# A two-layer decoder step on eight cores: the first layer's wide phases in plain float32, the older tokens in quarters of the array

## The chip, the cores and the metric

The program runs on all 8 cores of one Trainium2 chip, four cores on each of its two dies. The metric is the device time of the slowest core, in microseconds (us); the kernel before takes 693.59 us (median of three runs, 692.7 to 694.92). TensorE multiplies a stationary operand (loaded by LDWEIGHTS) with a moving one and writes to PSUM; VectorE (DVE), ScalarE (ACT) and GpSimd (POOL) do the elementwise work; SyncE (SP) issues the DMAs.

## The reference

One inference step of a decoder trunk of two layers, for 256 prompt tokens and 8 x 8 sample tokens, all in float32. Per layer:

```python
h = h + 0.5 * rmsnorm(swiglu(rmsnorm(h), w_f1_gate, w_f1_up, w_f1_down))   # d_ff 2816
z = rmsnorm(h) @ w_in                    # pool 512, short conv 3 x 512, conv module 2 x 512, gates 3 x 1024
ya = causal pooling, windows 2/4/8/16    # looks 15 tokens back
yb = bg * conv3(cg * v)                  # looks 2 tokens back
yc = silu(layernorm(conv31(ga * sigmoid(gg))))        # looks 30 tokens back
m = sum over branches of sigmoid(gate) * (branch @ w_out)
h = h + rmsnorm(m @ w_o)
h = h + 0.5 * rmsnorm(swiglu(rmsnorm(h), w_f2_gate, w_f2_up, w_f2_down))
h = h + rmsnorm((p @ w_ple_proj) * sigmoid(rmsnorm(h) @ w_ple_gate))
```

It returns the normed h and, per layer, the last 15, 2 and 30 inputs of the three branches (the states).

## The kernel before

**Tokens.** Every core computes 64 main tokens (cores 0 to 6 of the prompt, overlapping; core 7 the samples). The convolution of the first layer looks 30 tokens back, so in the first layer each core also carries 30 halo tokens through the first feed-forward net and through the inputs of the three branches. These are the wide phases (`f1_up`, `f1_dn`, `glu`, `short`, `pool`), with 94 tokens; all others have 64 (narrow).

**The stream.** All weights are read once, as 210 chunks of 128 x 2048 float32 (1 MB, four blocks of 128 x 512) in the order in which they are used. SP issues them (L452), at most four in flight (`FLIGHT`), into a ring `raw` of 10 slots; once the wide phases are over, six slots of `more` join it, in the place of `w_hi` and `w_lo`. A slot is free again when its chunk was multiplied (`chunk_done`, L451), or in a wide phase when it was split (`lo_ready`, L449).

**Wide phases (43 chunks).** The weights are split: ACT writes a rounded copy `w_hi` (L680), DVE the remainder `w_lo` (L867), and the tokens are split likewise into `xa`. TensorE then does three passes per block in the format float32r, hi x hi, hi x lo and lo x hi, with 94 stationary columns (L519 to L521). The 94 x 512 result goes through ACT (`z`), four transposes (L536) and DVE back to a layout with the features on the partitions.

**Narrow phases (167 chunks).** Plain float32 with 64 stationary columns: a bank pair of 2 x 512 outputs is computed by two blocks that stand in columns 0 to 63 and 64 to 127 of the array (`tile` 0 and 1, L514). A plain float32 matmul is two records of the profile, one in float32r is one.

**Posts.** After a block of the network (`ENDS`) comes a chain over ACT, TensorE, DVE and POOL that norms, adds to h and makes the next input; TensorE repeats small matmuls meanwhile (`keep_warm`, L561). The post of the first wide phase is `wide_post`, since h has 94 tokens there; `h_to_tokens` (L580) then turns h for the narrow part.

**States.** At step 18 of each mixer ACT copies the states to `hist` (L829) and issues the DMA that writes them (L831, 752 KB), in the middle of the stream. The next layer's `hist` is read after that write has landed.

Every engine's order is written out by hand, as a loop over the chunks c; what an engine does between two chunks is set by the steps in `Job` and by the constants of the mixer.

Of the kernel before, what the change touches and what calls it, by code (L numbers as in the profile page):

```python
# [22 lines left out]
F32R = mybir.dt.float32r  # L23
# [4 lines left out]
P = 128  # L28
# [7 lines left out]
MAIN, HALO = NSEQ * SLEN, CH  # L36
# [3 lines left out]
BANK = 512  # L40
# [3 lines left out]
WIDE_FIRST = [("f1_up", 2 * DFF // BANK, DT), ("f1_dn", D // BANK, FT), ("glu", 2, DT), ("short", 2, DT), ("bg", 1, DT),  # L44
              ("pool", 1, DT)]
PAIR_FIRST = [("f1_up", UPS, DT), ("f1_dn", 1, FT), ("glu", 1, DT), ("short", 1, DT), ("plbg", 1, DT)]
# [4 lines left out]
WIDE_PHASES = ("f1_up", "f1_dn", "glu", "short", "pool")  # L51
SCALED = {"f1_up": 0, "glu": 1, "short": 1, "pool": 1, "bg": 1, "plbg": 1, "gate1": 1, "gate0": 1, "gate2": 1, "f2_up": 2, "pg": 3}
# [10 lines left out]


Job = namedtuple("Job", "L ph i kt kind beg end evict turn use")
Block = namedtuple("Block", "q k tile start stop")
# [5 lines left out]
def kind_of(L, ph, i):  # L72
    if L == 0 and ph in WIDE_PHASES:
        return "wide"
    if ph == "bg":
        return "fold"
    return "half" if ph.endswith("_up") and i == UPS - 1 else "pair"


def plan():  # L80
# [8 lines left out]
    for L in range(DEPTH):  # L89
        for ph, count, kt in (PAIR_FIRST if L else WIDE_FIRST) + REST:  # L90
            beg, end = {}, {}
            kinds = [kind_of(L, ph, i) for i in range(count)]
            if kinds[0] in ("wide", "fold"):
                early = kt - BLOCKS if ph.endswith("dn") else 0
                order = [(i, k, None) for k in range(early) for i in range(count)] + \
                        [(i, k, None) for i in range(count) for k in range(early, kt)]
            else:
                ks = BY_PARTS if kt == DT else range(kt)
                order = [(i, k, tile) for i in range(count) for k in ks for tile in ((0, 1) if kinds[i] == "pair" else (None,))]
            first, last = {}, {}  # L100
            for i, k, tile in order:
                first.setdefault(i, k)
                last[i] = k
            for i, k, tile in order:
                beg.setdefault(i, len(chunks))
                end[i] = len(chunks)
                add(Block(len(jobs) + i, k, tile, k == first[i], k == last[i]))
            for i in range(count):
# [3 lines left out]
                elif ph in OUTS:  # L112
                    steps = [end[i]] * 3
                jobs.append(Job(L, ph, i, kt, kinds[i], beg[i], end[i], *steps))
# [7 lines left out]
WIDE_JOBS = [q for q, j in enumerate(JOBS) if j.kind == "wide"]  # L122

TURNED = {q: n for n, q in enumerate(q for q, j in enumerate(JOBS) if j.kind in ("wide", "fold", "half") or
                                     j.ph in ("f1_up", "f2_up", "glu", "short", "plbg"))}
# [3 lines left out]
SWI = {q: n for n, q in enumerate(q for q in WIDE_JOBS if JOBS[q].ph in SWIGLU)}  # L129
# [4 lines left out]

NARROW = {e: n for n, e in enumerate(e for e in ENDS.values() if e != (0, 0))}
# [8 lines left out]
def _gain_at(n):  # L144

    if n < GBUF:
        return 48 + 4 * n
# [4 lines left out]
H0_AT = _END_OF[0, 0] + 2  # L152
# [3 lines left out]
def _bank_uses():  # L156

    uses = []
    for c in range(NCHUNK):
        if c in ENDS and ENDS[c] in NARROW and ENDS[c] != (DEPTH - 1, 3):  # L160
            uses.append(("x", *NEXT[ENDS[c]]))
        if c in MIXED:
            uses.append(("m", MIXED[c]))
        if c == H0_AT:
            uses.append(("h0",))
        if c in GAIN_AT:
            uses.append(("gain", GAIN_AT[c]))
    return {u: n for n, u in enumerate(uses)}
# [4 lines left out]
XN = {NEXT[e]: n for e, n in NARROW.items()}  # L173

RING, HOLD, LEAD, PIECES, FILL = 10, 3, 2, 1, 3
# [4 lines left out]
WARM = dict(squares=4, rms=4, x=10)  # L180
# [1156 lines left out]
```

## Time and profile before

| | |
|---|---|
| median of 3 runs | 693.59 us (692.7 to 694.92) |
| the profiled execution | 699.88 us, span of its slowest core (core 3) 698.3 us |
| spans of cores 0 to 3 | 694.3, 694.5, 695.1, 698.3 us; granted TensorE clock 0.80 to 0.82 |
| spans of cores 4 to 7 | 689.9, 690.3, 688.4, 690.2 us; granted clock 0.96 to 0.97 |
| busy, core 3 | PE 603.7 us, DVE 198.3, ACT 158.6, POOL 75.4 |
| DMA, core 3 | 225.47 MB, mean 323 GB/s |

The profile is of one execution, and a little slower than the runs that were timed. The page shows the slowest core; busy time of TensorE is the time in which a matmul was under way, not its peak. The granted clock is TensorE's, in shares of 2.4 GHz.

### The profile page before, as it was taken

The page shows a single profiled execution, that of the slowest core. Times are in us where ns is not written, and L with a number is a line of the kernel's source. Part 1 is how long each engine was busy: PE and PEld are TensorE (multiplying, and loading weights), DVE is VectorE, ACT ScalarE, POOL GpSimd, SP SyncE. Part 2 cuts the span into 40 slices and gives each one's busy share as a digit, 9 for nine tenths or more (in the row PEclk, how much of TensorE's full clock was granted, in tenths as well). Part 3 has the DMA queues.
Part 4 walks back from the last instruction along what each step waited for, and adds up shares of the span by engine and source line. Part 5 has one row for each costly group of instructions (what it writes and reads, how often), then busy time and mean ns, then how long its engine had stood idle before and what let it go on. Part 6 is the DMA issues. An engine that isn't in the chain of part 4 may idle for free.

```text
span 698.3 us, 7596 instructions; the slowest of 8 cores (688.4 to 698.3 us)
## 1 busy us (share of the span) xinstructions
PE 603.7 (86%) x2429; PEld 271.7 (39%) x2429; DVE 198.3 (28%) x314; ACT 158.6 (23%) x213; POOL 75.4 (11%) x105
## 2 busy tenths in 40 slices
PE   2999999999999899887889876798878798887775
PEld 1677766866433333231343231232232232223233
DVE  3788877646631200000110000011621110000012
ACT  3777766355210101100011100011210001001001
POOL 0100000103850000000000000003750000000000
PEclk9988888678888888888878886888877788888887
DMA  8999999997999999999999999999999999999970
GB/s 258 342 343 342 331 329 338 342 340 244 314 338 321 341 337 345 344 330 343 341 337 344 339 340 333 336 344 340 344 328 320 340 339 335 335 334 336 343 272 15
DMA packets 31750, 225.47 MB, mean 323 GB/s; under 512 B 3536, under 2 KB 3664, under 8 KB 4832
## 3 DMA queue, kind: packets, MB, share of 16 engines
q1 hardware_dynamic: 31424, 223.45, 95.3%
q10 hardware_dynamic: 288, 1.54, 0.5%
q8 instruction: 21, 0.34, 0.2%
q14 instruction: 17, 0.14, 0.1%
HBM read 223.17 MB, written 1.80 MB: 322 GB/s over the span
## 4 chain that ended last, share of the span: by engine, by line
DMA 84%; PE 11%; issue 1%; DVE 1%; ACT 1%; SPq 1%; POOL 0%; POOLq 0%; ACTq 0%; DVEq 0%
DMA raw<-in_stream 66%; DMA more<-in_stream 18%; PE ps L519 2%; PE ps L521 2%; PE ps L520 2%; PE ps L514 2%; PE ps L561 1%; PE ps L547 1%; PE ps L503 1%; DVE w_lo L867 0%; POOL rms L1105 0%; ACT w_hi L680 0%; PE ps L536 0%; SPq L452 0%; DVE ht L992 0%
## 5 line engine op out<-in xcount | busy, mean ns | idle before, releaser
L514 PE MATMUL ps<-raw,xb 128*64 128x512 f32 x528 | 149.7, 709 | 16.2 <-DMA raw<-in_stream 13.1
L867 DVE TENSOR_TENSOR w_lo<-raw,w_hi 128x2048 fp32r<-128x2048 f32 (+2 forms) x71 | 102.8, 1453 | 37.2 <-ACT w_hi L680 36.9
L514 PE MATMUL ps<-more,xb 128*64 128x512 f32 x304 | 86.6, 706 | 13.5 <-DMA more<-in_stream 11.2
L680 ACT ACTIVATE w_hi<-raw 128x2048 fp32r<-128x2048 f32 (+1 forms) x44 | 82.4, 1876 | 50.7 <-DMA raw<-in_stream 31.6
L514 PEld LDWEIGHTS ps<-raw,xb 128*64 128x64 f32 x528 | 40.7, 154 | 104.4 <-issue 104.1
L1105 POOL TENSOR_TENSOR rms<-var,minus_half 128x1 f32<-128x1 f32 (+2 forms) x20 | 14.8, 743 | 560.9 <-DVE var L930 560.9
L519 PE MATMUL ps<-w_hi,xa 128*94 128x512 f32 x128 | 57.6, 450 | 13.1 <-DVE w_lo L867 13.0
L514 PE MATMUL ps<-raw,mid_main 128*64 128x512 f32 x168 | 50.4, 730 | 16.7 <-DMA raw<-in_stream 16.7
L886 DVE TENSOR_TENSOR gs<-ps,sig 128x256 f32<-128x256 f32 (+2 forms) x29 | 11.1, 383 | 179.8 <-ACT sig L728 178.9
L521 PE MATMUL ps<-w_lo,xa 128*94 128x512 f32 x128 | 56.3, 440 | 0.0
L520 PE MATMUL ps<-w_hi,xa 128*94 128x512 f32 x128 | 56.2, 439 | 0.0
L514 PEld LDWEIGHTS ps<-more,xb 128*64 128x64 f32 x304 | 23.5, 154 | 65.6 <-issue 65.4
L700 ACT ACTIVATE z<-ps,rms 128x512 f32<-128x512 f32 (+2 forms) x38 | 25.2, 664 | 101.9 <-PE ps L514 75.8
L1132 POOL TENSOR_TENSOR prod<-cseg,pars 128x496 f32<-128x496 f32 x32 | 37.1, 1186 | 10.4 <-DVE cc L1020 10.0
L514 PE MATMUL ps<-more,mid_main 128*64 128x512 f32 x96 | 28.0, 707 | 9.5 <-DMA more<-in_stream 9.5
L981 DVE TENSOR_TENSOR fg<-ps,gain 128x512 f32<-128x512 f32 x5 | 3.5, 691 | 114.1 <-ACT xm L766 114.1
L514 PEld LDWEIGHTS ps<-raw,mid_main 128*64 128x64 f32 x168 | 13.8, 158 | 50.9 <-issue 50.9
L519 PEld LDWEIGHTS ps<-w_hi,xa 128*94 128x94 f32 x128 | 24.0, 188 | 23.4 <-issue 14.4
L728 ACT ACTIVATE sig<-ps 128x256 f32<-128x256 f32 (+2 forms) x35 | 12.0, 344 | 84.9 <-PE ps L538 84.9
L561 PE MATMUL ps<-ident 128*128 128x128 f32 x148 | 27.8, 350 | 4.0 <-DVE part L974 4.0
L561 PEld LDWEIGHTS ps<-ident 128*128 128x128 f32 x148 | 24.4, 251 | 11.0 <-issue 11.0
L521 PEld LDWEIGHTS ps<-w_lo,xa 128*94 128x94 f32 x128 | 23.8, 186 | 10.5
(136 smaller groups left out, 476.9 us busy)
## 6 DMA issues: line engine op xcount, KB each, us to landing
raw<-in_stream SPq DMA_DIRECT2D x150, 1024.0 KB, 12.4
more<-in_stream SPq DMA_DIRECT2D x60, 1024.0 KB, 12.3
hist<-in_hist SPq DMA_DIRECT2D x2, 752.0 KB, 13.9
out_states<-hist ACTq DMA_DIRECT2D x2, 752.0 KB, 11.9
pw<-in_pool_w SPq DMA_DIRECT2D x2, 256.0 KB, 14.7
h<-in_x SPq DMA_DIRECT2D x1, 376.0 KB, 3.4
pars<-in_par SPq DMA_DIRECT2D x1, 348.5 KB, 4.6
out_y<-fg SPq DMA_DIRECT2D x1, 256.0 KB, 2.0
```

Source lines behind the costliest of these rows:

```text
L514: mm = pe.matmul(out, s, chunk(c, cols), start=b.start, stop=b.stop, skip_group_check=True)
L519: pe.matmul(out, s[:, 0:WIDE], hi, start=b.start, stop=False, skip_group_check=True)
L520: pe.matmul(out, s[:, WIDE:2 * WIDE], hi, start=False, stop=False, skip_group_check=True)
L521: mm = pe.matmul(out, s[:, 0:WIDE], lo, start=False, stop=b.stop, skip_group_check=True)
L561: pe.matmul(acc(q, slice(0, P), slice(0, P)), ident[:, :], ident[:, :], start=True, stop=True, skip_group_check=True)
L680: act.activation(w_hi[:, s % HOLD, cols], chunk(c, cols), ACT.Copy).then_inc(hi_ready, 2 // parts)
L700: act.activation(z[rows, n % 2, cols], acc(q, rows, cols), ACT.Copy, scale=scale).then_inc(z_ready, 1)
L728: act.activation(parts(sig, q), src, f).then_inc(sig_ready, 1)
L867: dve.tensor_tensor(w_lo[:, s % HOLD, cols], chunk(SPLIT[s], cols), w_hi[:, s % HOLD, cols].bitcast(F32), ALU.subtract).then_inc(lo_ready, ...
L886: a = step(dve.tensor_tensor(g, gate, parts(sig, q), ALU.mult))
L1105: pool.tensor_tensor(rms[0:rows, r:r + 1], var[0:rows, r:r + 1], minus_half[0:rows, :], ALU.pow).then_inc(rms_ready, 1)
L1132: pool.tensor_tensor(prod[:, n % 2, :].rearrange("p (s r k) -> p s r k", r=SLEN, k=CK), src, w, ALU.mult).then_inc(prod_ready, 1)
```

## The change

- A wide chunk is multiplied in plain float32, nothing is split: the 64 main tokens as in the narrow phases (two blocks side by side, 64 columns each), and then, from the same slot, the halo tokens in `halo_blocks`, with 32 stationary columns at column 0, 32, 64 or 96 of the array (`at = HALO * (2 * tile + odd)`). Even and odd rows of blocks gather in different quarters, and `fold_h` adds them when the halo result is turned. HALO is 32 tokens now.
- The halo has its own accumulator (`hacc`), its own copies and elementwise steps (`evict_halo`, `turn_halo`, `use_halo`) and its own h, `hh`, with token rows like `ht`. `wide_post` and `h_to_tokens` are gone; the post (0, 0) is the narrow one with the halo's steps added.
- All first-layer phases are laid out as in the second layer: 45 wide chunks (`pool` and `bg` are one phase `plbg`). The stream still has 210 chunks.
- The ring is 15 slots of `raw` from the first chunk on, and every slot is freed by `chunk_done`.
- The states of layer 0 are copied to a tile of their own, `kept`; both states are written by ACT when the last chunk has landed (`store_states`). The read of the second `hist` waits for the users of the first one alone.
- `keep_warm` is left out in the very last post.

```diff
-MAIN, HALO = NSEQ * SLEN, CH
+MAIN, HALO = NSEQ * SLEN, 32
...
-RING, HOLD, LEAD, PIECES, FILL = 10, 3, 2, 1, 3
+RING = 15
...
             for c in range(NCHUNK):
...
                     if c == MIX0[L] - 8:
                         if L:
-                            sp.wait_ge(stored, 16 * L)
-                            sp.wait_ge(poolw_done, L)
+                            for ready in (seg_c, seg_s, seg_a, poolw_done):
+                                sp.wait_ge(ready, L)
...
                 if c >= FLIGHT:
                     sp.wait_ge(*landed(c - FLIGHT))
-                b = SLOTS[c].prev
-                if b is not None:
-                    if b in SPLIT_AT and SLOTS[c].at < RING:
-                        sp.wait_ge(lo_ready, BLOCKS * (SPLIT_AT[b] + 1))
-                    else:
-                        sp.wait_ge(chunk_done, b + 1)
+                if c >= RING:
+                    sp.wait_ge(chunk_done, c - RING + 1)
...
-                    pe.wait_ge(lo_ready, BLOCKS * SPLIT_AT[c] + n + 1)
-                    hi, lo = (w[:, SPLIT_AT[c] % HOLD, cols] for w in (w_hi, w_lo))
-                    out = acc(b.q, slice(0, WIDE))
-                    pe.matmul(out, s[:, 0:WIDE], hi, start=b.start, stop=False, skip_group_check=True)
-                    pe.matmul(out, s[:, WIDE:2 * WIDE], hi, start=False, stop=False, skip_group_check=True)
-                    mm = pe.matmul(out, s[:, 0:WIDE], lo, start=False, stop=b.stop, skip_group_check=True)
+                if JOBS[CHUNKS[c][0].q].wide:
+                    mm = halo_blocks(c)
                 mm.then_inc(chunk_done, 1)
...
+            def halo_blocks(c):
+                for n, b in enumerate(CHUNKS[c]):
...
+                    s = (mid_halo if j.ph == "f1_dn" else xh)[:, b.k, :]
+                    for tile in (0, 1) if b.tile is None else (b.tile,):
+                        cols, to = columns(n, b, tile)
+                        at = HALO * (2 * tile + b.odd)
+                        mm = pe.matmul(hacc(b.q, slice(at, at + HALO), to), s, chunk(c, cols), start=b.first_pair,
+                                       stop=b.last_pair, skip_group_check=True)
...
+            def turn_halo(q):
+                pe.wait_ge(zh_ready, WIDE_JOBS.index(q) + 1)
+                take_bank(("hfm", q))
+                for k in range(tiles(JOBS[q])):
+                    mm = pe.matmul(ps[:, TURNB, 2 * HALO * k:2 * HALO * (k + 1)], zh[:, k * P:(k + 1) * P], fold_h[:, :], start=True, stop=True)
+                mm.then_inc(bank_full, 1)
...
             def post(L, n):
...
+                if (L, n) == (0, 0):
+                    halo_rows()
+                    pe.wait_ge(var_ready, RMS[0, "post0"] + 1)
+                    halo_stat(RMS[0, "post0h"], 2)
+                if not last:
+                    to_features(("x", *NEXT[L, n]), ht, ht_ready, 2 * NARROW[L, n])
+                if (L, n) == (0, 0):
+                    halo_to_features(1, h_ready, 1)
...
+            def store_states(L, tile):
+                act.wait_ge(staged, 3 * (L + 1))
+                act.dma_start(states[L], tile[:, :]).then_inc(stored, 16)
...
             for c in range(NCHUNK):
+                if c == NCHUNK - 1:
+
+                    act.wait_ge(*landed(c))
+                    store_states(0, kept)
+                    store_states(1, hist)
...
                     if at == STAGE_AT:
...
-                        act.wait_ge(staged, 3 * (L + 1))
-                        act.dma_start(states[L], hist[:, :]).then_inc(stored, 16)
```

TensorE, inside `f1_up` of the first layer. Before: the last two of a chunk's four blocks, the transposes of an earlier job, and a block of the next chunk.

```order
L519 MATMUL ps<-w_hi,xa 94x512
L520 MATMUL ps<-w_hi,xa 94x512
L521 MATMUL ps<-w_lo,xa 94x512
L519 MATMUL ps<-w_hi,xa 94x512
L520 MATMUL ps<-w_hi,xa 94x512
L521 MATMUL ps<-w_lo,xa 94x512
L536 MATMUL ps<-ident,z 128x94 x4
L519 MATMUL ps<-w_hi,xa 94x512
```

And now, two whole chunks with both turns between them (`xb` are the main tokens, `xh` the halo's, `zh` the halo's copied result).

```order
L501 MATMUL ps<-raw,xb 64x512 x4
L521 MATMUL ps<-raw,xh 32x512 x4
L531 MATMUL ps<-ident,z 128x128 x4
L543 MATMUL ps<-fold_h,zh 128x64 x4
L501 MATMUL ps<-raw,xb 64x512 x4
L521 MATMUL ps<-raw,xh 32x512 x4
```

A chunk went from twelve matmuls of 94 columns to four of 64 and four of 32, and each turn has a second group behind it.

TensorE at the post between the first feed-forward net and the first mixer, as it stands now (L576 is `keep_warm`, L550 `halo_rows`, L569 `halo_stat`).

```order
L521 MATMUL ps<-raw,mid_halo 32x512 x4
L576 MATMUL ps<-ident 128x128 x4
L563 MATMUL ps<-ss,fold 128x2
L576 MATMUL ps<-ident 128x128 x4
L550 MATMUL ps<-zh,fold_h 64x512
L569 MATMUL ps<-ss,same_h 128x2
L584 MATMUL ps<-ident,ht 128x128 x4
L591 MATMUL ps<-ident,hh 128x64 x4
L501 MATMUL ps<-raw,xb 64x512 x4
L521 MATMUL ps<-raw,xh 32x512 x4
```

The halo's steps stand between the main ones, and the first chunk of the mixer stands behind both.

ScalarE at the end of the program: before, the mixer of the second layer with its write, which is followed by all of f2 and the last post.

```order
L829 ACTIVATE hist<-aseg 128x480
L831 DMA out_states<-hist 128x1504
L714 ACTIVATE gt<-ps,rms 128x512
L834 ACTIVATE bgs<-cc 128x256
```

And now the last rows of the program: both writes stand ahead of the last gate.

```order
L762 ACTIVATE xm,ss<-ps 128x512
L762 ACTIVATE xm,ss<-ht 128x512
L800 DMA out_states<-kept 128x1504
L800 DMA out_states<-hist 128x1504
L721 ACTIVATE gt<-ps,rms 128x512
L762 ACTIVATE xm,ss<-part 128x512
```

The writes moved from two mixers to one place, on the engine that the last post needs next.

## Rows read from the trace of the kernel before

**Rows 1.** The page: DMA share and rate by slice, bytes by queue.
```profile
DMA  8999999997999999999999999999999999999970
GB/s 258 342 343 342 331 329 338 342 340 244 314 338 321 341 337 345 344 330 343 341 337 344 339 340 333 336 344 340 344 328 320 340 339 335 335 334 336 343 272 15
...
q10 hardware_dynamic: 288, 1.54, 0.5%
```

**Rows 2.** The chain that ended last, shares of the span by engine.
```profile
DMA 84%; PE 11%; issue 1%; DVE 1%; ACT 1%; SPq 1%; POOL 0%; POOLq 0%; ACTq 0%; DVEq 0%
```

**Rows 3.** Stretches of core 3: length, busy us per engine, clock, DMA share, GB/s.
```profile
160.00:190.00 30.00, 30.00 (x128) 15.73 (x126) 19.48 (x32) 10.96 (x17) 18.37 (x16) 0.81 0.85 271
190.00:230.00 40.00, 37.82 (x156) 13.30 (x154) 9.70 (x21) 6.28 (x12) 11.87 (x23) 0.81 1.01 329
230.00:500.00 270.00, 231.57 (x908) 80.12 (x904) 29.92 (x75) 25.88 (x54) 18.66 (x23) 0.80 1.00 340
500.00:530.00 30.00, 24.43 (x91) 8.78 (x91) 9.10 (x20) 4.64 (x9) 15.79 (x26) 0.74 1.00 323
```

**Rows 4.** The same first stretch on core 0 and on core 5.
```profile
160.00:190.00 30.00, 30.00 (x128) 15.95 (x126) 19.36 (x32) 11.33 (x18) 17.82 (x16) 0.81 0.87 285
...
160.00:190.00 30.00, 28.45 (x136) 13.13 (x134) 19.32 (x32) 12.70 (x20) 21.33 (x19) 1.00 1.00 338
```

**Rows 5.** TensorE in a narrow phase of core 3: start, length, instructions.
```profile
258.09 8.63 PE L514 MATMUL ps<-more,xb 128*64 128x512 f32 x32
266.65 0.75 PE L538 MATMUL ps<-ident,z 128*128 128x128 f32 x4
267.33 8.63 PE L514 MATMUL ps<-raw,xb 128*64 128x512 f32 x32
```

**Rows 6.** Groups of the page, core 3: busy us, mean ns.
```profile
L514 PE MATMUL ps<-raw,xb 128*64 128x512 f32 x528 | 149.7, 709 | 16.2 <-DMA raw<-in_stream 13.1
...
L519 PE MATMUL ps<-w_hi,xa 128*94 128x512 f32 x128 | 57.6, 450 | 13.1 <-DVE w_lo L867 13.0
```

**Rows 7.** TensorE, core 3, other shapes: one tile alone, and 128 columns.
```profile
201.75 0.63 PE L547 MATMUL ps<-ones,cv 128*64 128x2 f32 x7
...
179.04 1.17 PE L534 MATMUL ps<-fold,z 128*128 128x64 f32 x8
...
674.38 1.33 PE L561 MATMUL ps<-ident 128*128 128x128 f32 x8
```

**Rows 8.** Issue to landing of the stream's chunks, median us.
```profile
raw<-in_stream SPq DMA_DIRECT2D x150, 1024.0 KB, 12.4
```

**Rows 9.** Start of the program, core 3.
```profile
1.97 0.43 SPq L433 DMA_DIRECT2D rows<-in_rows  x1
...
10.96 2.00 ACT L680 ACTIVATE w_hi<-raw 128x1024 fp32r<-128x1024 f32 x2 [4.16 <-DMA raw<-in_stream]
```

**Rows 10.** A narrow post on TensorE, core 3: last chunk before, first behind.
```profile
670.76 2.33 PE L514 MATMUL ps<-raw,mid_main 128*64 128x512 f32 x8 [0.59 <-DMA raw<-in_stream]
...
677.76 2.33 PE L514 MATMUL ps<-raw,xb 128*64 128x512 f32 x8 [0.68 <-DVE xb L1000]
```

**Rows 11.** ScalarE's two state writes, core 3: length of the issue.
```profile
193.60 3.96 ACTq L831 DMA_DIRECT2D out_states<-hist  x1
...
508.53 0.34 ACTq L831 DMA_DIRECT2D out_states<-hist  x1
```

**Rows 12.** The end of core 5: last chunk, gate, warm-up matmuls, sum of squares, last DMA.
```profile
677.70 1.94 PE L514 MATMUL ps<-raw,xb 128*64 128x512 f32 x8 [0.45 <-DMA raw<-in_stream]
...
680.12 0.69 ACT L714 ACTIVATE gt<-ps,rms 128x512 f32<-128x512 f32 x1 [9.13 <-PE ps L514]
...
682.24 0.19 ACT L766 ACTIVATION_READ_ACCUMULATOR xm<-part 128x1 f32 x1
...
682.72 0.28 PE L554 MATMUL ps<-ss,fold 128*128 128x2 f32 x2
...
687.89 0.35 SPq L454 DMA_DIRECT2D out_y<-fg  x1
```

More of the change, by code:

```diff
@@ L59 @@
 CW = BLOCKS * BANK
-Job = namedtuple("Job", "L ph i kt kind beg end evict turn use")
-Block = namedtuple("Block", "q k tile start stop")
+Job = namedtuple("Job", "L ph i kt kind wide beg end evict turn use")
+Block = namedtuple("Block", "q k tile start stop odd first_pair last_pair")
 BY_PARTS = (0, 4, 1, 5, 2, 6, 3, 7)
 def kind_of(L, ph, i):
[L73 to L76, printed above, removed]
     return "half" if ph.endswith("_up") and i == UPS - 1 else "pair"
@@ L524, in turn @@
             def turn(q):
[L526 to L527 removed]
+                n = TURNED[q]
                 pe.wait_ge(z_ready, n + 1)
[L529 to L538 removed]
@@ L539, in turn @@
-                mm.then_inc(turned, 1)
-            def stat(r, first, cols, ready, halves, tiles=DT):
-                of = sq if tiles == DT else sq_ln
-                for k in range(tiles):
-                    if k % (DT // 2) == 0:
-                        pe.wait_ge(ready, halves - (tiles - 1 - k) // (DT // 2))
-                    mm = pe.matmul(ps[0:cols, STATB, 2 * r:2 * r + 2], of[:, k, first:first + cols], ones[:, 0:2],
-                                   start=k == 0, stop=k == tiles - 1, skip_group_check=True)
+                wait_before("fm", q)
@@ new lines, in halo_rows, with ln_stat @@
+            def halo_rows():
+                pe.wait_ge(zh_ready, WIDE_JOBS.index(Q[0, "f1_dn", 0]) + 1)
+                take_bank(("hr",))
+                pe.matmul(ps[0:2 * HALO, TURNB, :], fold_h[:, :], zh[:, :], start=True, stop=True).then_inc(bank_full, 1)
+            def ln_stat(L):
+                r = RMS[L, "ln"]
+                pe.wait_ge(ln_sq, L + 1)
+                for k in range(WT):
+                    mm = pe.matmul(ps[0:MAIN, STATB, 2 * r:2 * r + 2], sq_ln[:, k, :], ones[:, 0:2],
+                                   start=k == 0, stop=k == WT - 1, skip_group_check=True)
@@ L593, in spread_gain, with spread_gain_h @@
                 mm.then_inc(bank_full, 1)
+            def spread_gain_h():
+                take_bank(("gain_h",))
+                for half in range(2):
+                    pick = ident[0:2 * GAINS, half:half + 1].broadcast_to([2 * GAINS, HALO])
+                    mm = pe.matmul(ps[HALO * half:HALO * (half + 1), TURNB, :], pick, rows[0:2 * GAINS, :], start=True, stop=True,
+                                   skip_group_check=True)
+                mm.then_inc(bank_full, 1)
             def spread_out(r, t):
@@ L1204, in _bank @@
     ups = {"f1_up": "w_f1_gate w_f1_up", "f2_up": "w_f2_gate w_f2_up"}
-    if ph in ups and kind == "wide":
-        return two(*(i[k][L] for k in ups[ph].split()))
     if ph in ups:
```

665 lines of the change are left out of this document (299 added, 366 removed).

## Prediction

> **What bounds the kernel now.** I read the slices of the page first. From the second slice to the last but two the 16 DMA engines are busy all the time and bring 330 to 344 GB/s, with one real dent, 244 and 314 GB/s in slices 10 and 11 [rows 1]. The chain of waits agrees: 84% of it is DMA, 11% TensorE [rows 2]. So the kernel is bound by reading 210 chunks; what can be won is the time in which the stream runs below its pace, and what lies before the first chunk and behind the last. The pace: 12.4 us from issue to landing with four in flight [rows 8], 3.1 us per chunk; by bytes (1.049 MB at 340 GB/s) 3.08.
>
> Then I cut core 3 into stretches [rows 3]. Between 230 and 500 us the stream runs at 340 GB/s, my reference. Three stretches are below it:
> - 160 to 190 us: 271 GB/s, DMA share 0.85, TensorE busy for all 30 us. Lost: 30 x (1 - 271/340) = 6.1 us. This is the end of the wide phases, where slots come free too late. Core 0 loses 4.9 us there (285), core 5 nothing (338), and its clock is 1.00 instead of 0.81 [rows 4].
> - 190 to 230 us: 329 GB/s at a full DMA share, 1.3 us lost, and 0.77 MB of what moved is the write of the states (half of the 1.54 MB of q10 [rows 1]), 2.3 us. Together 3.6 us.
> - 500 to 530 us: 323 GB/s, 1.5 us and again 2.3, 3.8 us.
>
> **The change: the two writes.** They leave the stream and are issued when its last chunk is in. By bytes alone that is 4.5 us, with the lower rate around them 7.4. I take 7.0, nearer to the upper end, since the DMA share is full in both stretches and only the writes set them apart; all cores gain it.
>
> At the end they cost something. Both stand on ScalarE ahead of the last gate. The first issue on its queue took 3.96 us, the second 0.34 [rows 11]; the stream ran in both cases, so I put the 4 us down to the first use of the queue, which now falls at the end. The last chunk of core 5 had landed by 677.7 and its gate started at 680.1 [rows 12]: 2.4 us of cover against 4.3 + 0.1 of issues, so 2.0 us more. The bounds are 0 (if the idle queue takes both in 0.34) and 4.5. Core 3 pays nothing: its last chunk was multiplied late. The writes themselves (1.54 MB, 4.5 us and some latency) are done before the output leaves, 10.2 us after the last chunk landed [rows 12], unless something lengthens them by as much again.
>
> **Small edits.** The last post's warm-up goes: the sum of squares is ready at 682.24 + 0.19 and its matmul's last record starts at 682.72 [rows 12], so 0.3 us less. One more DMA issue stands before the stream, 0.45 us [rows 9]. The input bytes are the same. No splitting means that ACT and DVE lose most of their work in the wide phases; they do not end any wait of the stream except through TensorE, so that is worth nothing of its own.
>
> **TensorE in the wide phases.** This decides. What the trace shows, at the clock of 0.81:
> - A narrow chunk takes (266.65 - 258.09)/4 = 2.14 us, a turn of four transposes with the changes of form around it 0.68 [rows 5]. One record starts every 2.14/8 = 0.268 us, yet is 0.709 us long [rows 6]: it streams for 2 x 0.268 and the rest is its end. So the two halves of the array work at the same time, fully.
> - The loads of stationary operands don't limit it: on a single tile of 64 columns seven records of 2 moving columns take 0.63 us [rows 7], under 0.1 each, and a load of 32 columns should not be longer.
> - A halo block streams the same 512 columns as a main block, whatever its width. Four of them are 8 records of 0.536 us: 1.07 us if all four quarters work at the same time, 2.14 if two do, 4.3 one after another. No row shows quarters; 1.07 to 4.3 are the ends. I take 1.07: the halves overlap without loss, and the four blocks of a chunk go to four different quarters and to one accumulator bank, as the halves do.
> - A change between forms: four transposes at 1.33/8 to 0.13 each are 0.53 of the 0.68 [rows 5, 7], so 0.15; two per wide chunk, 0.3.
>
> A wide chunk is then 2.14 + 1.07 + 0.3 = 3.5 us. Of 45, two (the half job of f1_up, 256 columns) take 1.9. Chunks: 43 x 3.5 + 3.8 = 154. Turns before chunk 44 is done: eight, 0.7 for the main part and 1.3 for the halo (the group of the same shape took 1.17 [rows 7]), about 15. Four spreads of gains at 1.2 (two records' streams and a change): 5. The post after f1_dn: a narrow one keeps the stream's matmuls away from 673.0 to 677.8, 4.7 us [rows 10]; the halo adds a copy, `halo_rows` (two records on one tile, 1.07), squares, two DVE steps and transposes, each 0.5 to 0.7, about 4; with 2 us for a clock that falls meanwhile (0.74 over the stretch with such chains at 500 to 530 [rows 3]), 11. Start: the first chunk lands at 11.0 [rows 9], plus 0.4, plus 1.5 allowed for the first chunk, 13. Chunk 44 is done at 13 + 154 + 15 + 5 + 11 = 198.
>
> The stream needs that slot for chunk 59, which it would issue when chunk 55 lands: 11.4 + 55 x 3.1 + 3.0 (1.03 MB of histories and pool weights) = 185; with three chunks still in flight it runs dry at 194. So at a clock of 0.81 the stream stalls for 198 - 194 = 4 us, in place of the 6.1 and 4.9 us of before; with errors of 3 us in the sum, 0 to 7. I take 3.5. At full clock TensorE's part shrinks by a fifth and there is no stall.
>
> **The sum,** against the profiled execution (span 698.3, 699.88 us in all, 0.9% above the median of 693.59):
> - core 3: 698.3 - 6.1 - 7.0 - 0.3 + 0.45 + 3.5 = 688.9
> - core 0: 694.3 - 4.9 - 7.0 - 0.3 + 0.45 + 2.0 + 3.5 = 688.0
> - core 5: 690.3 - 0.2 - 7.0 - 0.3 + 0.45 + 2.0 = 685.2
>
> The slowest core goes from 698.3 to 688.9, the execution from 699.88 to 690.5. Core 3 was an outlier of its die; a typical slowest core (as core 0) gains 6.3, the outlier 9.4. From the median that is 687.3 and 684.2; I forecast 686.
>
> **Rivals.**
> 1. *The quarters overlap, but not fully.* From 1.07 us per chunk on, every 0.1 us costs 4.3 us of stall at the 0.81 clock, since the slack is used up; the gain is gone at 1.25 us. At 1.33 us the stall grows by 43 x 0.26 = 11 us: 697. For it: nothing in the trace has four tiles; against: two lose nothing [rows 5]. The Trainium skill ("TensorE: Matmul & The Clock Gate", section "Measured speedup vs the span model") has three 32-column tiles at 2.38 times one, 79% of full, and 1.07/0.79 would be 1.35; no row here shows it.
> 2. *Two at a time, and slower than before.* Each block is two records on one tile, one behind the other. If the order of the program is kept strictly, the second record of a block can only overlap with the first of the next, and never are more than two tiles at work. The halo part takes 2.14 us instead of 1.07, chunk 44 is done 46 us later, all of it stall: 732. For it: two is all that was ever seen. Against: in that case a lone chunk would need five streams of 0.536, 2.7 us and its end, and lone chunks take 2.33 [rows 10]. The Trainium skill (same page, "The mechanism") says that matmuls start and end in program order, which is this rival's rule; by it the time would be that of this rival.
> 3. *The writes are not what slows those stretches,* or the late ones lengthen the end: nothing of the 7.0 us stays, the rest of the sum does: 693. The mixer's work and its reads fall into the same stretches; against it, the bytes alone are 4.5 us.
>
> **How the numbers follow.** Forecast 0.58 (682 to 690), rival 1 0.11 (697), rival 2 0.13 (732), rival 3 0.11 (693), something unseen on either side 0.07. The measurement can tell 0.3%, 2.1 us, from no change. Faster: the forecast and some of what is unseen, 0.61; the same: rival 3, 0.12; slower: rivals 1 and 2 and the rest, 0.27. The range must reach past rival 1 and stops before rival 2: 681 to 708. The forecast's own range is 682 to 690.
>
> **What would show it.** Halo groups (L521, 8 records) of about 1.07 + 0.2 us would confirm the quarters, 2.3 us rival 2. The stretch from 160 to 230 at 335 GB/s or more on all cores would confirm that slots come in time; SP waiting for TensorE's `chunk_done` long and often would refute it. The stretch of 500 to 530 at 340 GB/s confirms the price of the writes. At the end, ScalarE's first state write of some 4 us with the gate right behind confirms that term; two issues of 0.34 would put the time 2 us lower. What makes the forecast wrong is above all a halo group over 1.25 us.

## The result, and the profile after

The changed kernel takes 686.9 us (median of 4 executions, 686.64 to 687.86), the kernel before, timed beside it, 693.45 (692.7 to 694.92): a ratio of 0.9897 with a 95% interval of 0.988 to 0.9915 (the two medians alone give 0.9906). It is 1% faster, 6.6 us by the medians. The forecast was 686. But not every term of the sum behind it held: two were not there, with opposite signs, and the sections below take it apart.

The profiled execution took 686.72 us; its slowest core is core 0 (span 684.9 us, granted clock 0.98). Cores 1 to 7 took 681.2 to 684.0 us, at clocks of 0.93 to 0.98. No core is at the 0.80 to 0.82 of the first die in the profile of before.

The page of the changed kernel, core 0: DMA share and GB/s in 40 slices, and the chain that ended last.

```profile
DMA  8999999999999999999999999999999999999992
GB/s 242 335 343 342 334 317 344 338 342 348 324 341 341 342 341 315 351 342 346 341 321 346 344 335 331 342 328 340 341 340 346 338 326 338 333 343 341 345 304 118
...
DMA 87%; PE 10%; issue 1%; SPq 1%; DVE 0%; ACT 0%; POOLq 0%; POOL 0%; ACTq 0%; DVEq 0%
```

The kernel is bound as before: by the stream. In slices 10 and 11, where the dent was (244 and 314 GB/s [rows 1]), it is now 348 and 324. The 118 in the last slice (before, 15) is mostly the state writes, beside the end of the program.

The same stretches as [rows 3], on core 0: length, busy us of PE, PEld, DVE, ACT and POOL, granted clock, DMA share, GB/s.

```profile
160.00:190.00 30.00, 28.43 (x160) 11.36 (x158) 15.27 (x33) 7.51 (x16) 20.51 (x27) 1.00 0.99 331
190.00:230.00 40.00, 31.95 (x149) 12.72 (x145) 8.09 (x19) 3.18 (x8) 3.56 (x9) 0.96 1.01 342
230.00:500.00 270.00, 191.73 (x872) 67.73 (x870) 32.81 (x77) 27.32 (x56) 25.62 (x29) 0.98 1.00 338
500.00:530.00 30.00, 21.75 (x105) 8.18 (x101) 5.20 (x14) 2.88 (x6) 8.55 (x20) 1.00 1.00 345
```

190 to 230 went from 329 to 342 GB/s, 500 to 530 from 323 to 345, and both now carry weights only. 230 to 500 is as it was (338, before 340). 160 to 190 is at a DMA share of 0.99, but compare it with care: the clock there is 1.00, before it was 0.81 [rows 3, 4].

SyncE's waits say the same. All that held the stream back was the landing of earlier chunks; a wait for TensorE's `chunk_done` occurs on none of the eight cores (columns: us in total, times, longest; the second line is the wait for the output).

```profile
SPq L445 <- DMA raw<-in_stream: 557.8, 206, 7.2
SPq L449 <- DVE fg L983: 23.6, 1, 23.6
```

And this is the question that the prediction called decisive, the quarters of the array. TensorE on core 3, two wide chunks, at a clock of 1.00 (start, length, instructions), and from the page of core 0 the group of the halo blocks (busy us, mean ns of a record):

```profile
18.79 1.94 PE L501 MATMUL ps<-raw,xb 128*64 128x512 f32 x8
20.66 1.07 PE L521 MATMUL ps<-raw,xh 128*32 128x512 f32 x8
21.65 1.94 PE L501 MATMUL ps<-raw,xb 128*64 128x512 f32 x8
...
L521 PE MATMUL ps<-raw,xh 128*32 128x512 f32 (+1 forms) x288 | 36.7, 586 | 0.0
```

The main part takes 20.66 - 18.79 = 1.87 us, the halo part 21.65 - 20.66 = 0.99, the chunk 2.86. What one record needs is read where no change of form comes between: two chunks of a narrow phase on core 0, at full clock, and what follows them.

```profile
351.35 3.65 PE L501 MATMUL ps<-raw,xb 128*64 128x512 f32 x16
354.93 1.07 PE L601 MATMUL ps<-rows,ident 18*64 18x512 f32 x4
```

The two take 354.93 - 351.35 = 3.58, so the second adds 3.58 - 1.87 = 1.71, and a record, two at a time, streams for 1.71 / 4 = 0.43 us. Six such streams (four for the main part, two for the halo's in four quarters) are 2.57; the other 0.29 of the 2.86 is the two changes of form. In the group, 288 records of 586 ns make 169 us and fit into 36.7: 4.6 under way at a time, where a record's length includes its end, which lies beside the next. And the halo part's eight records start in two fours (start of the first, time until the last one's end, and how many):

```profile
20.66 0.64 PE L521 MATMUL ps<-raw,xh 128*32 128x512 f32 x4
...
21.11 0.61 PE L521 MATMUL ps<-raw,xh 128*32 128x512 f32 x4
```

The four of the first row start within 0.02 us of each other, and the next four come 0.45 us later. All four quarters work at once.

The turns and the post behind the first feed-forward net, core 0, then the end of the last wide chunk (44):

```profile
120.83 1.16 PE L576 MATMUL ps<-ident 128*128 128x128 f32 x8
...
123.14 1.07 PE L550 MATMUL ps<-zh,fold_h 128*64 128x512 f32 x2
...
129.54 3.24 PE L501 MATMUL ps<-raw,xb 128*64 128x512 f32 x8
...
163.03 1.00 PE L543 MATMUL ps<-fold_h,zh 128*128 128x64 f32 x8
...
168.69 1.06 PE L521 MATMUL ps<-raw,xh 128*32 128x512 f32 x8
```

The post keeps the stream's matmuls away from 120.8 to 129.5, 8.7 us. Chunk 44 is done at 168.69 + 1.06 = 169.8. By the prediction's model the stream runs dry only at 194, so TensorE is 24 us early, at this clock.

The end of the program, core 0: the last matmuls, the two state writes, the gate, the first matmul of the last norm, the last DMA.

```profile
672.50 0.38 ACTq L800 DMA_DIRECT2D out_states<-kept  x1
672.52 1.94 PE L501 MATMUL ps<-raw,xb 128*64 128x512 f32 x8 [0.25 <-DMA raw<-in_stream]
672.97 0.39 ACTq L800 DMA_DIRECT2D out_states<-hist  x1
674.66 0.69 ACT L721 ACTIVATE gt<-ps,rms 128x512 f32<-128x512 f32 x1 [9.84 <-PE ps L501]
...
677.11 0.35 PE L563 MATMUL ps<-ss,fold 128*128 128x2 f32 x2 [2.65 <-ACT xm L762]
...
682.55 0.34 SPq L450 DMA_DIRECT2D out_y<-fg  x1
```

Both issues, 0.38 and 0.39 us, are over at 673.4, while the chunk's matmuls run until 674.5; the gate starts when these end. The writes cost the end nothing that is seen here. From the last chunk's landing to the output's issue it is 682.55 - 672.50 = 10.05 us, before 10.2 on core 5 [rows 12].

### The profile page after: what moved, and what is told of

The parts are those of the page before. It is cut to its first block, busy times and chain, and to the rows that moved or that the text cites. A ratio compares the mean times of both kernels' runs of the same rounds, so it can differ in the third digit from the quotient of the medians.

```text
span 684.9 us, 7502 instructions; the slowest of 8 cores (681.2 to 684.9 us)
## 1 busy us (share of the span) xinstructions
PE 523.2 (76%) x2592; PEld 182.9 (27%) x2592; DVE 93.6 (14%) x228; ACT 77.0 (11%) x164; POOL 73.6 (11%) x113
## 3 DMA queue, kind: packets, MB, share of 16 engines
q10 hardware_dynamic: 288, 1.54, 0.5%
## 4 chain that ended last, share of the span: by engine, by line
DMA 87%; PE 10%; issue 1%; SPq 1%; DVE 0%; ACT 0%; POOLq 0%; POOL 0%; ACTq 0%; DVEq 0%
DMA raw<-in_stream 87%; PE ps L501 6%; PE ps L521 3%; PE ps L543 0%; PE ps L601 0%; PE ps L531 0%; ACT xm L762 0%; PE ps L563 0%; DVE ht L955 0%; SPq L447 0%; SPq L445 0%; DVE part L935 0%; ACT gt L721 0%; POOLq L230 0%; SPq L432 0%
## 5 line engine op out<-in xcount | busy, mean ns | idle before, releaser
L501 PE MATMUL ps<-raw,xb 128*64 128x512 f32 (+1 forms) x1216 | 280.5, 587 | 77.1 <-DMA raw<-in_stream 68.9
L501 PEld LDWEIGHTS ps<-raw,xb 128*64 128x64 f32 x1216 | 84.8, 137 | 239.6 <-issue 236.2
L501 PE MATMUL ps<-raw,mid_main 128*64 128x512 f32 x352 | 87.1, 615 | 37.7 <-DMA raw<-in_stream 37.7
L1069 POOL TENSOR_TENSOR rms<-var,minus_half 128x1 f32<-128x1 f32 (+1 forms) x22 | 12.0, 550 | 555.5 <-DVE var L913 555.5
L521 PE MATMUL ps<-raw,xh 128*32 128x512 f32 (+1 forms) x288 | 36.7, 586 | 0.0
L697 ACT ACTIVATE z<-ps,rms 128x512 f32<-128x512 f32 (+1 forms) x30 | 19.7, 658 | 135.0 <-PE ps L501 101.0
L501 PE MATMUL ps<-raw,ys 128*64 128x512 f32 x96 | 23.1, 600 | 8.3 <-DMA raw<-in_stream 7.4
L991 DVE TENSOR_REDUCE cc<-prod 128x16 f32<-128x496 f32 x32 | 21.0, 667 | 24.5 <-POOL prod L1096 24.5
L501 PE MATMUL ps<-raw,xm 128*64 128x512 f32 x64 | 17.7, 703 | 2.9 <-DMA raw<-in_stream 1.7
L531 PE MATMUL ps<-ident,z 128*128 128x128 f32 x112 | 18.8, 287 | 0.0
L576 PE MATMUL ps<-ident 128*128 128x128 f32 x112 | 16.0, 286 | 1.8 <-DVE part L935 1.8
L576 PEld LDWEIGHTS ps<-ident 128*128 128x128 f32 x112 | 13.6, 191 | 7.6 <-issue 7.6
L584 PE MATMUL ps<-ident,ht 128*128 128x128 f32 x32 | 6.7, 304 | 10.2 <-DVE ht L955 5.9
```

The costliest lines, as they stand in the source:

```text
L501: mm = pe.matmul(acc(b.q, slice(MAIN * tile, MAIN * (tile + 1)), to), stationary(j, b.k), chunk(c, cols), start=b.start, stop=b.stop, skip ...
L521: mm = pe.matmul(hacc(b.q, slice(at, at + HALO), to), s, chunk(c, cols), start=b.first_pair, stop=b.last_pair, skip_group_check=True)
L531: mm = pe.transpose(fm(q)[:, k, :], z[:, n % 2, k * P:(k + 1) * P], ident[:, :])
L576: pe.matmul(acc(q, slice(0, P), slice(0, P)), ident[:, :], ident[:, :], start=True, stop=True, skip_group_check=True)
L584: mm = pe.transpose(ps[:, TURNB, k * P:(k + 1) * P], src[:, k * P:(k + 1) * P], ident[:, :])
L697: act.activation(z[:, n % 2, cols], acc(q, slice(0, P), cols), ACT.Copy, scale=scale).then_inc(z_ready, 1)
```

## The experiments

Each kernel was timed against the kernel before on its own chip; ratios are to that, and they are of means, so they can differ a little from the ratio of the two medians. Two theories stood at the start. *The writes:* the gain is the two state writes leaving the stream, and the wide phases only had to be fast enough. *The wide phases:* TensorE's shorter path to chunk 44 is part of the gain, as the dent at 160 to 190 in [rows 3, 4] suggests.

### The kernel before, its writes at the end

```diff
+        kept = sb("kept", [NSTATE])
...
+                if c == NCHUNK - 1:
+                    act.wait_ge(*landed(c))
+                    for L, tile in ((0, kept), (1, hist)):
+                        act.wait_ge(staged, 3 * (L + 1))
+                        act.dma_start(states[L], tile[:, :]).then_inc(stored, 16)
...
-                        act.wait_ge(staged, 3 * (L + 1))
-                        act.dma_start(states[L], hist[:, :]).then_inc(stored, 16)
```

It has five slots of `more` instead of six, to make room for `kept`.

> The kernel before, with one edit: the states of layer 0 are kept in a tile of their own (it takes the place of the sixth late slot, so 15 slots in the narrow phases) and both state writes are issued by ScalarE when the last chunk has landed. Everything of the wide phases stays (float32r, split weights). Theory W (the gain is the two writes): 693.4 - 7 = 686.5, as the changed kernel. Theory S (the gain is slots that come free in time in the wide phases): 693. Both have a part: 688 to 691. The two issues on ScalarE take 0.4 us each if the 4 us of the first one before came from the running stream, 4 us for the first if they came from the first use of the queue.

Measured: 685.93 us against 691.9, ratio 0.9923 (0.9903 to 0.9944). Its slowest core, core 3:

```profile
160.00:190.00 30.00, 30.00 (x131) 15.08 (x131) 18.36 (x33) 12.66 (x22) 20.14 (x18) 0.87 0.93 307
190.00:230.00 40.00, 36.15 (x165) 13.64 (x163) 9.12 (x20) 3.96 (x8) 9.96 (x22) 0.93 1.00 340
...
500.00:530.00 30.00, 20.66 (x102) 8.08 (x102) 6.29 (x16) 3.36 (x6) 10.50 (x22) 1.00 0.99 345
...
SPq L453 <- PE ps L505: 6.3, 2, 4.7
```

The writes alone bring 6.0 us by the medians, 5.3 by the ratio, whose interval is 3.9 to 6.7. Both of their stretches are at 340 GB/s and above. The dent before them is smaller on this core, 307 GB/s at a clock of 0.87, 2.9 us lost, and SP still waits 6.3 us for TensorE there. So a dent can stay in a kernel with the old wide phases although no die is at 0.81, and here the slowest core had it.

### The changed kernel, its writes inside the stream

```diff
                 if c == NCHUNK - 1:
-                    act.wait_ge(*landed(c))
-                    store_states(0, kept)
-                    store_states(1, hist)
...
+                        store_states(L, hist if L else kept)
```

> The changed kernel with the two state writes back at step 18 of each mixer, in the stream; the rest stays. Theory W: 686.9 + 7 = 694, the gain gone whole. By the bytes alone (1.54 MB at 340 GB/s): 691.4. Theory S: 687. The first issue on ScalarE takes about 4 us again if it is the running stream that holds it up.

Measured: 691.19 us, ratio 0.9992 (0.9982 to 1.0002). Core 3:

```profile
190.00:230.00 40.00, 37.45 (x171) 15.14 (x168) 8.22 (x19) 3.14 (x7) 7.56 (x19) 0.87 1.00 329
...
500.00:530.00 30.00, 20.26 (x90) 7.04 (x87) 6.37 (x15) 3.36 (x6) 12.38 (x23) 0.94 1.00 319
```

With the writes back in their places the gain is gone, and the two rates are those of before to within 4 GB/s. All the rest of the change (float32, quarters, ring, layout) is worth 0.1% here, with an interval that just includes nothing.

This execution also has wide chunks at the clock for which the prediction was worked out. Core 4, where 170 to 175 us shows 0.81:

```profile
168.34 2.33 PE L501 MATMUL ps<-raw,xb 128*64 128x512 f32 x8
170.60 1.26 PE L521 MATMUL ps<-raw,xh 128*32 128x512 f32 x8
171.79 2.33 PE L501 MATMUL ps<-raw,xb 128*64 128x512 f32 x8
```

A chunk takes 171.79 - 168.34 = 3.45 us there, against 2.86 at full clock.

### The halo multiplied twice

```diff
+                for n, b in enumerate(CHUNKS[c]):
+                    ...
+                        mm = pe.matmul(hacc(b.q, slice(at, at + HALO), to), s, chunk(c, cols), start=False,
...
+            pool.tensor_scalar(fold_h[:, :], fold_h[:, :], 0.5, None, ALU.mult).then_inc(const_ready, 1)
```

Every halo block runs a second time (L529) into the same sums, which `fold_h` then halves.

> The changed kernel with every halo block multiplied twice (the result is halved again where the halo is folded), so 1.0 us more of TensorE per wide chunk: what it would cost if quarters went only two at a time. In the profile after, chunk 44 was done at about 170 us at full clock, and the stream would run dry at about 194. With 43 us more TensorE is done at 213: 19 us of stall, 706, if the slots are what limits; at a clock of 0.81 some 10 to 20 more. If the stream does not depend on TensorE there: 687.

Measured: 713.04 us, ratio 1.0313 (1.0286 to 1.0339), 28.4 us above the next kernel, the changed one with a shorter ring, on the same chip. Core 3: the stretch of the wide phases' end, the last wide chunk, and SP's wait.

```profile
160.00:190.00 30.00, 26.41 (x147) 8.45 (x150) 4.19 (x12) 4.11 (x10) 2.16 (x4) 0.84 0.52 153
...
221.03 1.04 PE L529 MATMUL ps<-raw,xh 128*32 128x512 f32 x8
...
SPq L447 <- PE ps L529: 86.9, 21, 14.2
```

Chunk 44 is done at 221.03 + 1.04 = 222.1. The prediction's model (the stream runs dry at 194, and all that is later is stall) gives 28.1 us; this core's span is 29.4 above that of the same core in the next kernel. The other cores finish chunk 44 at 209 to 222, for which the model gives 15 to 28 us, and their spans are 14 to 26 above; over all eight the mean is 20 by the model and 22 measured, with 5.6 us as the largest difference. So the model holds to a few us, and the changed kernel, at 169.8, is well inside it. I had expected 213 for chunk 44 and 706 us: four of the cores come near to it, at 209 to 210, and the slowest two, whose clock fell to 0.84 in 160 to 190, are behind it, at 222.

The repeated blocks also give the price of eight records without a change of form. On this core, at full clock:

```profile
20.83 1.06 PE L521 MATMUL ps<-raw,xh 128*32 128x512 f32 x8
21.71 1.04 PE L529 MATMUL ps<-raw,xh 128*32 128x512 f32 x8
22.68 2.11 PE L501 MATMUL ps<-raw,xb 128*64 128x512 f32 x8
```

Both rounds take 22.68 - 20.83 = 1.85 us, one alone takes 0.99, so the second adds 0.86: 2 x 0.43, four quarters without loss. It is also about what the change would have cost with the quarters two at a time.

### The changed kernel with 10 slots

```diff
-RING = 15
+RING = 10
```

> The changed kernel with 10 slots instead of 15. At full clock a wide chunk takes TensorE 2.87 us against 3.1 of the stream, so 10 slots are enough but for the post between f1_dn and glu (8.7 us): 687, no change. If the 15 slots carry the gain (theory S): 690 or more. On cores with a clock of 0.81 a wide chunk takes 3.5 us and 10 slots would cost some us.

Measured: 684.63 us, ratio 0.9897 (0.988 to 0.9914). Its core 2, the slowest with a span of 683.0 us, waits a little for slots (core 5 more, 25 us in all, and its span is 680.6), at no cost in the end:

```profile
SPq L447 <- PE ps L521: 8.8, 6, 2.9
SPq L447 <- PE ps L501: 5.8, 4, 2.5
```

The 15 slots carry none of the gain. On this chip the price of the writes inside the stream is 691.19 - 684.63 = 6.6 us (5.2 to 7.9 with both intervals), in two kernels that differ by the ring besides.

### The kernel before, profiled a second time

> The kernel before, profiled a second time. Theory A (the clock of 0.81 on die 0 belonged to the one execution that was profiled before): the granted clock is 0.93 or more on all cores, the stretch from 160 to 190 us moves 305 GB/s or more, and the span is 688 to 693 us. Theory B (0.81 is what the split wide phases draw): the clock of the first die is again near 0.81 and the stretch is at 271 to 285 GB/s. On the issue of the first state write: if the first use of ScalarE's queue costs 4 us, it is 3.9 to 4.0 us here too; in the kernels with the writes at the end and in the one with changed wide phases and the writes inside, it took 0.38, so I expect 0.38.

Nothing is changed in it. It took 691.05 us; clocks are 0.956 to 0.975 on all cores. Core 5, the slowest, and the two state writes of core 3 (shortest, median and longest issue in ns, first and last start):

```profile
160.00:190.00 30.00, 30.00 (x138) 14.28 (x136) 18.94 (x33) 12.38 (x20) 21.52 (x19) 0.93 0.99 330
190.00:230.00 40.00, 34.91 (x172) 14.46 (x171) 8.88 (x20) 4.22 (x9) 8.66 (x20) 0.96 1.00 328
...
500.00:530.00 30.00, 19.58 (x96) 7.45 (x93) 6.11 (x14) 3.36 (x6) 11.79 (x23) 1.00 1.00 328
...
L831 ACTq DMA_DIRECT2D out_states<-hist x2: 339/2406/4472, 186.3 to 502.3; - x2
```

The dent of 271 GB/s is not there: 330 to 339 on all eight cores, at most 0.9 us lost. A dent on every core of a die belonged to an execution in which that die ran at 0.81, not to the kernel's usual time. The low rates of the two stretches with writes are there again. And the long first issue comes back, 4.5 us: it does belong to that kernel. My expectation of 0.38 was wrong.

### Eight chunks in flight

```diff
-FLIGHT = 4
+FLIGHT = 8
```

> The changed kernel with eight chunks in flight in place of four. Theory A (four chunks keep all 16 DMA engines busy, the pace of 3.1 us per chunk is that of the memory and the engines): within 0.3% of the changed kernel, 685 to 689 us, issue to landing doubles from 12.4 to 25 us. Theory B (gaps between chunks still cost some tenths of a per cent, above all where smaller reads are mixed in): 681 to 685 us, and the slices at 323 to 330 GB/s rise to 340.

Measured: 686.54 us against 691.72, ratio 0.9921 (0.9904 to 0.9938). Not better than four in flight, while the time from issue to landing doubled to 24.8 us, as expected. The page, core 2:

```profile
GB/s 240 340 347 339 345 306 340 341 344 345 330 339 336 345 345 340 334 332 350 342 346 329 340 343 334 343 335 332 346 342 342 341 332 341 340 346 341 332 267 109
```

The slices are as before, the low one (306) too. Queueing more does not speed up the stream. What is left to set its pace is the memory or the DMA engines, and no run here tells which. The Trainium skill ("DMA: Bandwidth & Descriptors", section "Specifications") puts what the memory gives one core at about 358 GB/s; the 338 to 342 of the long stretches are 95% of that.

### One read in place of two, in longer rows

```diff
-                        sp.dma_start(hist[:, :], hist_dram[L]).then_inc(hist_in, 16)
-                        sp.dma_start(pw[:, :, :], pool_w.rearrange("p (l g d) -> p l g d", l=DEPTH, d=P)[:, L]).then_inc(pw_in, 16)
+                        sp.dma_start(both[:, :], hist_dram[L]).then_inc(hist_in, 16)
```

`RING` is 12.

> The changed kernel, with the histories and the pool weights of a layer read as one DMA of 128 rows of 8 KB (padded to the shape of a chunk, 1.05 MB in place of 1.03 MB) into one tile, and 12 ring slots to make room. Theory A (reads in shorter rows, 6 KB and 2 KB, run the stream below its pace, as the writes did): 1.0 to 2.5 us less than the changed kernel, 684 to 686 us, and the slices around 76 to 110 us rise from 323 to 330 GB/s to 338 or more. Theory B (only bytes count for reads, the slower slices have another cause): within 0.5 us of the changed kernel.

Measured: 682.98 us, ratio 0.9883 (0.9864 to 0.9902), the lowest so far. First a stretch of the changed kernel on core 0, then two of this one on core 1:

```profile
76.00:92.00 16.00, 16.00 (x128) 6.18 (x126) 1.43 (x5) 3.13 (x7) 0.00 (x0) 1.00 0.99 323
...
76.00:92.00 16.00, 16.00 (x128) 6.23 (x120) 1.33 (x4) 3.13 (x7) 0.00 (x0) 1.00 1.00 340
92.00:110.00 18.00, 18.00 (x106) 4.55 (x102) 0.93 (x4) 0.50 (x2) 0.00 (x0) 1.00 1.01 320
```

76 to 92, where the side reads are, rose from 323 to 340 GB/s, 16 x (1 - 323/340) = 0.8 us, and there is a second such read; over all eight cores the mean rose from 326 to 337. 92 to 110 did not rise (330 in the changed kernel, 320 now; the means are 329 and 327). It was repeated beside the changed kernel, below.

### The writes inside the stream, twice

```diff
                 act.dma_start(states[L], tile[:, :]).then_inc(stored, 16)
+                act.dma_start(again[L], tile[:, :]).then_inc(stored, 16)
```

`again` is a second tensor in device memory; the rest is the kernel with its writes inside.

> The changed kernel with the state writes inside the stream, at step 18 of each mixer, and each written twice: once to its place and once more to a second tensor in device memory, 1.54 MB more in all. Theory A (a write in the stream costs more than its bytes, in proportion to its bytes: 6.6 us for 1.54 MB): 6 to 7 us above the kernel with the writes inside once, 697 to 698 us. Theory B (what goes beyond the bytes is a fixed cost of each place where a write meets the stream): only the bytes are added, 4.5 us, 695 to 696 us.

Measured: 695.64 us, ratio 1.0064 (1.004 to 1.0088). Against 0.9992 for one write, on another chip, that is 0.72%, 5.0 us, and the two intervals together (the root of the sum of 0.10% and 0.24% squared) leave 1.8 us either way. The bytes alone are 4.5. Both 4.5 and 6.6 lie in it. But one of the executions in that mean took 704.35 us, with one die at a clock of 0.85; the ten others took 694.1 to 696.5, on average 695.3, and with them the difference is 4.1 us. So the second write seems to cost its bytes and no more (theory B), and the surplus, if it is real, belongs to the first; it isn't settled.

### Four kernels on one chip

The last four ran on one chip, to compare the variants directly. This chip was slower: the kernel before took 702.82 us on it (698.9 to 705.13). One is the changed kernel without its state writes, so the states are missing from its output:

```diff
-                act.dma_start(states[L], tile[:, :]).then_inc(stored, 16)
```

> The changed kernel without the two writes of the states; they are computed and copied, but never leave, so the states are missing from the output. It prices what the writes cost at the end. Theory A (beside an idle stream, behind issues of 0.4 us, they cost nothing): within 0.5 us of the changed kernel, timed on the same chip. Theory B (the two issues ahead of the last gate and their traffic beside the output still cost part of the 2.0 us of my sum): 1 to 2 us less.

The others are the kernel with one side read, the kernel before with its writes at the end, and the changed kernel.

> The kernel with one side read per layer in 8 KB rows and 12 slots, beside the changed kernel on one chip. If the shorter rows of those reads cost stream time, it is 1.0 to 3.5 us under the changed kernel; if the earlier 683.0 us against 686.5 us for another variant was that variant's own loss or the chip's, within 0.7 us.

> The kernel before with only the state writes moved to the end, beside the changed kernel on one chip. Theory A (the change of the wide phases and of the ring is worth nothing where the clock is at 0.93 or more, since no chunk waits for TensorE then): within 0.7 us of the changed kernel. Theory B (the wide phases still carry part of the gain, through the slowest core's dent at 160 to 190 us): 1 to 3 us above it.

> The changed kernel itself, as the common yardstick of this chip for the three others: 685 to 687 us, 0.9% to 1.1% under the kernel before.

| kernel | us | ratio to before (95%) |
|---|---|---|
| changed | 692.92 | 0.9869 (0.9837 to 0.9901) |
| changed, no state writes at all | 693.65 | 0.9884 (0.9846 to 0.9921) |
| before, writes at the end | 694.19 | 0.9893 (0.9859 to 0.9926) |
| changed, one side read | 691.28 | 0.9842 (0.9812 to 0.9872) |

The changed kernel is 1.3% faster here, not the 0.9% to 1.1% that I wrote; its interval reaches to 0.9901. Nor were its 692.92 us the 685 to 687 that I expected, since the whole chip is slower. Without any state writes nothing is gained; the timing leaves 3 us either way, and that the writes are free at the end rests on the trace of the tail above. The kernel before with its writes moved is above the changed one here, and was above the one with 10 slots on the earlier chip, both times by 1.3 us in the medians and by 1.7 to 1.8 us in the ratios; both times the intervals overlap. With the 0.1% of the kernel whose writes are inside, the wide phases may be worth 0 to 2 us; more is not in the runs, and it is likely rather than shown. The traces have a place for it: here too one core of the kernel before with its writes moved kept a dent, core 3, though it wasn't the slowest of the eight (length, busy us, clock, DMA share and GB/s, as before).

```profile
160.00:190.00 30.00, 30.00 (x146) 15.69 (x146) 21.19 (x31) 14.70 (x21) 16.48 (x14) 1.00 0.96 311
```

The one side read is 1.6 us below the changed kernel, as its theory has it, with intervals that overlap: likely, not shown.

## Why the prediction was right, and where it was not

- **The stream bounds, and the gain is the writes (-7.0).** Right. Measured by putting them back: 6.6 us; by moving them alone: 6.0 us. That is nearly the whole gain. Rival 3 is out. That their price is more than the 4.5 us of their bytes is shown by the first of the two alone (5.2 to 7.9); the interval of the second, 3.9 to 6.7, includes 4.5.
- **Four quarters at a time (1.07 us per chunk).** Right: eight records in four quarters add 0.86 at full clock, 2 x 0.43, and the prediction's 2 x 0.536 is the same at 0.81. Rivals 1 and 2 are out. The Trainium skill ("TensorE: Matmul & The Clock Gate", section "Measured speedup vs the span model") has 2.38 times one for three tiles of 32 columns; here four gain 4 x 2 x 0.43 / 0.86 = 4 times, 3.5 times with the changes of form in it (0.99), and the trace decides. That records start in order is seen here too. What was wrong in rival 2 is that the two records of a block stand one behind the other while the next block waits: then four records could not start within 0.02 us, never more than two quarters could have been at work, and the part would have lasted about twice as long.
- **A wide chunk of 3.5 us.** Right at the clock for which it was worked out: 3.45 at 0.81, 2.86 at full clock. The two changes of form, priced at 0.3, take 0.29.
- **Chunk 44 done at 198.** It was done at 169.8, and the difference is the clock, not the sum. Scaled by 3.45 / 2.86, the some 151 us that TensorE works between the first chunk and chunk 44 grow by 31, so at 0.81 it would be done near 200 (an estimate; no profile of the changed kernel has a core at 0.81 all the way). Inside the sum errors offset each other: the two chunks of the half job were taken at 1.9 us and last as long as all others (2.87 at full clock), there are five spreads of gains in place of four, but a turn is shorter (1.42 at full clock, where 2.0 at 0.81 was priced) and the post was 8.7 us, not 11.
- **The dry time of 194.** Right within a few us: with the halo work doubled, the stalls of the eight cores are 14 to 29 us where the model says 15 to 28.
- **The stall, +3.5 in place of -6.1 and -4.9.** This step failed. I took the die at 0.81 in the one profile for the kernel's usual state, though the page showed the other die at 0.96 and the profiled execution 0.9% above the median. In the second profile of before all cores are at 0.956 or more, and there is hardly a dent to win (0.9 us at most); in the changed kernel's profile there is no stall at all. For core 0 that is a net of -1.4 that was not there, but for the 0 to 2 us that the wide phases may bring. Whether the changed kernel stalls with a die at 0.81, as forecast, stays open.
- **ScalarE's issues at the end, +2.0.** This step failed too. They took 0.38 and 0.39 us under the last chunk's matmuls. "The first use of the queue" was a guess from one row: with the writes inside, the changed kernel's first use took 0.38 us as well, in the same place of the stream, while the kernel before took 3.96 and, the second time, 4.5.
- **The small edits (-0.3, +0.45).** Too small to be seen in a time; 10.05 in place of 10.2 us from the last landing to the output agrees in sign with the first, but the gain of 0.3 isn't shown.

Put together for an execution at full clock, with the writes as measured and the small edits as priced: -6.6 - 0.3 + 0.45 = -6.5 us, and the kernel went from 693.45 to 686.9. My sum for core 0 had -1.4 net for the stall, -7.0, +2.0 and +0.15, which is -6.3, and the 686 stands 1.3 us lower only because I went half the way to the gain of core 3, 9.4, an outlier of the die at 0.81. That the forecast is so close is luck in part: a gain and a cost that were both absent nearly cancelled.

## What to carry to other kernels

When the DMA engines are busy from end to end, look for what else they carry: a small write in the middle of a stream of reads cost here at least about the time of its bytes (6.0 and 6.6 us in two comparisons, where the bytes are 4.5), and moving it behind the last read took that off the time. Before a dent in the stream is priced, compare the granted clocks of the dies and the profiled execution with the median; a stretch that is slow at 0.81 and full at 1.00 need not be there in most executions, and a sum worked out at one clock has to be worked out again at the other. And a large rewrite whose engine was not the bound moves little: here it took the matmul path from just in time to 24 us early, and the time changed by 0.1% in one comparison and by at most about 2 us in two others.

## What the runs showed of the hardware

- Four blocks with 32 stationary columns each, plain float32, in four quarters of the array, at full clock: eight records of 512 moving columns add 0.86 us, four times as fast as one after another (0.43 us each). Two halves with 64 columns: 1.71 us for eight. The changes from the one form to the other and back cost 0.29 us per chunk; with them the parts take 0.99 and 1.87.
- 1.54 MB written within a saturated stream of reads cost 6.0 and 6.6 us in two comparisons (intervals 3.9 to 6.7 and 5.2 to 7.9; 4.5 by bytes); a second copy of the same writes beside them added 4.1 to 5.0 us; after the stream, the issues lie beside the last matmuls, and no cost was seen (the timing leaves 3 us).
- More DMAs in flight (8 in place of 4) did not change the rate of 340 GB/s.
- One chip read more slowly than the others throughout: 334 to 338 GB/s in the changed kernel's long stretch in place of 338 to 340, and 0.9% to 1.6% more time for the four kernels that ran on it and on another. Core 1 there:

```profile
230.00:500.00 270.00, 189.31 (x864) 67.47 (x866) 30.08 (x74) 26.16 (x54) 20.43 (x24) 0.99 1.00 334
```

- Left open: why the first state write of the kernel before occupies ScalarE's queue for 3.7 to 5.8 us on every core, in both profiles, and in no other kernel. By the profile nobody waits for it.
